# Four of eight channel chunks of a long convolution on ScalarE and GpSimd in place of two on TensorE

## The chip, the cores and the metric

The kernel runs on one core of one Trainium2 chip. Its time is device time in microseconds (us) for one launch. The engines are named as the profile does: PE is TensorE, DVE is VectorE, ACT is ScalarE, POOL is GpSimd, SP is SyncE.

## The reference, cut to what matters

Two transformer blocks in float32 on 256 tokens of width 2048. The change lies in the first block, in one of its two branches: a gated, causal, depthwise convolution of 31 taps over 1024 channels. The other branch, latent attention, is computed from the same product with `w_in`, and both are joined in front of `w_out`.

```python
z = h @ w_in[l]
conv_in, q_lat, kv_lat, k_rope = z[..., :c1], z[..., c1:c2], z[..., c2:c3], z[..., c3:]
a, g = jnp.split(conv_in, 2, axis=-1)
u = a * jax.nn.sigmoid(g)
u = causal_depthwise_conv(u, conv_w[l], conv_b[l])      # 31 taps, each channel by itself
u = jax.nn.silu(layernorm(u, conv_ln_g[l], conv_ln_b[l]))
...
attn = causal_attention(q_full, k_full, v)
mix = jnp.concatenate([rmsnorm(u, conv_out_norm[l]), rmsnorm(attn, attn_out_norm[l])], axis=-1) @ w_out[l]
```

## The kernel before, in words

Activations lie channel-major: 128 channels on the partitions, 256 tokens along the row. The 1024 channels of the convolution are eight such chunks. `ar` is one large tile of 88 chunks of 256 numbers that holds nearly all intermediate results; Z1, U1 and so on are first chunks in it.

**Weights.** Every product with a weight matrix keeps float32 precision by a split. SP loads a raw tile of four blocks of 128 rows by 512 columns. ACT rounds half of it at a time to `w_hi` (line 423), DVE subtracts that from the raw half and so makes `w_lo` (line 429), and PE multiplies both (lines 740 and 743). Such a half is called a unit here. ACT may be four units ahead of PE, since `w_hi` has four buffers; DVE follows ACT, and PE follows DVE. When PE has all of a group of columns, ACT copies half of the result (line 465) and DVE adds the other half (line 570) and scales it (line 581).

**Stages around the change.** In order: `conv_in` (the convolution's input and gate, four groups of columns), `latents` (three groups; 24 units, the last eight of 640 columns), `uq` and `ukv` (the attention's projections), the rotary tables, the attention with eight heads, and then `w_out`. Each engine runs a program written out by hand in the order of these stages. Between units a generator called `filler` may add a piece of other work: `turn` calls `next(filler)` once behind each unit's split, from the fifth unit of a stage on.

**The convolution before.** DVE's filler is `conv_steps` (line 1116): it multiplies four chunks of input and gate (line 1119), then does one tap of four chunks for each unit, 31 times; then the same for the other four chunks, of which it does only two, since `CV` is 6. A tap is one instruction per chunk, y += w * shifted u (line 1134). What is left of the filler runs in one piece behind the rotary embedding, ahead of the attention. The last two chunks go to PE: ACT makes 62 diagonal matrices of 128x128 in the tile `tx` (`diag_act`, line 1149), and PE multiplies each with the shifted input and sums the 31 taps in PSUM (`long_conv_pe`, line 1158), between the rotary products (lines 1088 and 1090) and the attention (lines 1205 and 1208). In `conv_norms_dve`, which DVE runs between the heads, the two sums get their bias (line 1792), and then the layer norm begins.

**GpSimd before** computes nothing: it sets constants, starts small loads, and in `column_pool` (lines 1434 and 1436) turns one row of scales into columns, by way of HBM, for the last two groups of `ukv`.

Of the kernel before, what the change touches and what calls it, by code (L numbers as in the profile page):

```python
# [20 lines left out]
ACT = mybir.ActivationFunctionType  # L21
# [3 lines left out]
P = 128  # L25
# [119 lines left out]
def build(nc, A, out):  # L145
    with ExitStack() as ctx:
# [968 lines left out]

        def conv_steps(dve):
            for k in range(2):
                dve.wait_ge(u_sig, k + 1)
                nc.vector.tensor_tensor(ar[:, U1 + 4 * k:U1 + 4 * k + 4, :], ar[:, Z1 + 4 * k:Z1 + 4 * k + 4, :],
                                        ar[:, Z1 + 8 + 4 * k:Z1 + 12 + 4 * k, :], ALU.mult).then_inc(u_done, 1)  # L1120
                dve.wait_ge(u_done, k + 1)
                yield
                mine = range(4 * k, min(4 * k + 4, CV))
                for s in range(CONV_K):
                    if s:

                        dve.wait_ge(tap1, 4 * k * CONV_K + len(mine) * s)
                    for c in mine:
                        y, u = ar[:, Z1 + c, :], ar[:, U1 + c, :]
                        w = col("conv_w", c * CONV_K + CONV_K - 1 - s)  # L1130
                        if s == 0:
                            nc.vector.tensor_scalar(y, u, w, col("conv_b", c), ALU.mult, ALU.add).then_inc(tap1, 1)
                        else:
                            nc.vector.scalar_tensor_tensor(y[:, s:T], u[:, 0:T - s], w, y[:, s:T],  # L1134
                                                           ALU.mult, ALU.add).then_inc(tap1, 1)
                    yield


        CV = CC - 2
        diag = tx[:].rearrange("p c t -> p (c t)").rearrange("p (n k) -> p n k", k=P)  # L1140
        diag_done, conv_pe = sem("diag_done"), sem("conv_pe")

        def diag_act(act):

            act.wait_ge(products, AHEAD_P + G["w_out"].p0)
            act.wait_ge(aux_loaded, 16 * N_AUX)
            for c in range(CV, CC):
                for s in range(CONV_K):
                    nc.scalar.activation(diag[:, (c - CV) * CONV_K + s, :], ident[:], ACT.Copy,
                                         scale=col("conv_w", c * CONV_K + CONV_K - 1 - s)).then_inc(diag_done, 1)  # L1150
# [1036 lines left out]
```

## Time and profile before

| what | value |
|---|---|
| median of 3 runs | 2773.63 us (2773.52 to 2780.64) |
| the profiled execution | 2775.24 us, its span 2773.5 us |
| PE busy | 2583.9 us, 93% |
| DVE busy | 1687.7 us, 61% |
| ACT busy | 1278.5 us, 46% |
| POOL busy | 19.3 us, 1% |
| mean granted clock of PE | 0.957 |

The rows of the trace that the prediction uses stand in a section below. In a row of the timeline the first number is the start in us from the span's beginning, the second how long it took; `x4` means four instructions merged in one row; in brackets stands how long the engine had been idle before, and what ended that. A line number is one of the kernel before. A row of instructions that follow each other closely shows a little more than the distance from start to start, since the end of one lies over the start of the next.

### The profile page before, as it was taken

The numbers are of one execution on the slowest core, as the hardware profiler recorded it, in microseconds if no ns is written. First come the engines' busy times: TensorE is split into PE (matmuls) and PEld (weight loads), VectorE is DVE, ScalarE is ACT, GpSimd is POOL, SyncE is SP. The second block draws the span as 40 slices with busy tenths as digits, with TensorE's granted clock in tenths as the row PEclk, the third lists the DMA queues.
The fourth block names the chain that finished last, engine by engine and source line by source line (L and its number), as shares of the span: only waits on it lengthen the run. The fifth ranks groups of instructions, "written<-read, shape, count | busy, mean of one in ns | idle before, by whom it ended". The sixth has DMA issues, their size and how long they took to land.

```text
span 2773.5 us, 36912 instructions
## 1 busy us (share of the span) xinstructions
PE 2583.9 (93%) x14342; PEld 2222.7 (80%) x14342; DVE 1687.7 (61%) x2185; ACT 1278.5 (46%) x1646; POOL 19.3 (1%) x40
## 2 busy tenths in 40 slices
PE   6999597999999999979999878899799999999997
PEld 5878386888888888868878557788688888888886
DVE  5899565665565644455685435376676676675454
ACT  4445555544444444454444422355454444444342
POOL 0000000000000000000010000000000000000000
PEclk9999699999999999999999858999999999999999
DMA  6553053555555555535565300155356555655563
GB/s 205 174 152 107 0 168 121 183 193 185 187 191 184 194 183 182 185 129 177 194 198 195 116 0 1 40 166 185 120 162 194 183 193 184 191 187 189 166 207 121
DMA packets 235786, 436.15 MB, mean 157 GB/s; under 512 B 14232, under 2 KB 32680, under 8 KB 235552
## 3 DMA queue, kind: packets, MB, share of 16 engines
q1 hardware_dynamic: 232368, 424.02, 47.3%
q0 software_dynamic: 2160, 6.44, 0.7%
q10 hardware_dynamic: 1152, 4.19, 0.4%
q8 instruction: 76, 1.25, 0.2%
q14 instruction: 30, 0.25, 0.0%
HBM read 432.51 MB, written 3.69 MB: 157 GB/s over the span
## 4 chain that ended last, share of the span: by engine, by line
PE 87%; DVE 8%; ACT 3%; issue 2%; DMA 1%; DVEq 0%; SPq 0%; ACTq 0%
PE ps L740 50%; PE ps L743 25%; DVE w_lo L429 2%; PE ps L1372 1%; DVE ar L1134 1%; PE ps L1158 1%; PE ps L1352 1%; PE ps L1729 1%; PE ps L726 1%; PE ps L728 1%; PE ps L729 1%; PE ps L1726 1%; PE ps L1205 1%; PE ps L977 1%; PE ps L1720 1%
## 5 line engine op out<-in xcount | busy, mean ns | idle before, releaser
L740 PE MATMUL ps<-x,w_hi 128*128 128x512 f32 x4704 | 1495.6, 400 | 67.4 <-DVE x L878 28.3
L429 DVE TENSOR_TENSOR w_lo<-w_raw,w_hi 128x1024 fp32r<-128x1024 f32 (+3 forms) x820 | 986.3, 1208 | 782.5 <-ACT w_hi L423 780.4
L423 ACT ACTIVATE w_hi<-w_raw 128x1024 fp32r<-128x1024 f32 (+3 forms) x820 | 852.5, 1045 | 1003.9 <-PE ps L743 942.6
L743 PEld LDWEIGHTS ps<-x,w_lo 128*128 128x128 f32 x4704 | 892.3, 190 | 210.9
L743 PE MATMUL ps<-x,w_lo 128*128 128x256 f32 x4704 | 931.3, 280 | 0.0
L740 PEld LDWEIGHTS ps<-x,w_hi 128*128 128x128 f32 x4704 | 725.1, 191 | 73.8 <-issue 54.9
L740 PE MATMUL ps<-h,w_hi 128*128 128x512 f32 x1408 | 443.4, 396 | 5.0 <-DVE w_lo L429 5.0
L743 PEld LDWEIGHTS ps<-h,w_lo 128*128 128x128 f32 x1408 | 264.7, 188 | 62.2
L743 PE MATMUL ps<-h,w_lo 128*128 128x256 f32 x1408 | 276.9, 278 | 0.0
L740 PEld LDWEIGHTS ps<-h,w_hi 128*128 128x128 f32 x1408 | 214.6, 189 | 6.0 <-DVE w_lo L429 5.8
L465 ACT ACTIVATE half<-ps 128x512 f32<-128x512 f32 x182 | 106.6, 592 | 108.4 <-PE ps L743 108.4
L1134 DVE SCALAR_TENSOR_TENSOR ar<-ar,cols 128x255 f32<-128x255 f32 (+29 forms) x180 | 73.5, 464 | 0.8
L1372 PE MATMUL ps<-ar,ident_s 16*128 16x256 f32 x96 | 39.0, 582 | 14.0 <-ACT ar L1624 7.3
L570 DVE TENSOR_TENSOR ar<-half,ps 128x512 f32<-128x512 f32 (+3 forms) x62 | 40.4, 666 | 9.2 <-ACT half L465 8.9
L1372 PEld LDWEIGHTS ps<-ar,ident_s 16*128 16x128 f32 x96 | 27.1, 291 | 22.5 <-issue 8.6
L863 ACT ACTIVATE x<-xt,cols 128x256 fp32r<-128x256 f32 x80 | 34.8, 497 | 20.2 <-DVE xt L1991 20.2
L1654 ACT ACTIVATE tx<-ps 128x1024 f32<-128x1024 f32 x12 | 12.3, 1024 | 53.2 <-PE ps L1720 53.2
L570 DVE TENSOR_TENSOR up<-half,ps 128x512 f32<-128x512 f32 x44 | 30.1, 684 | 10.9 <-ACT half L465 10.9
L878 DVE SCALAR_TENSOR_TENSOR x<-xt,cols,x 128x256 fp32r<-128x256 f32 x80 | 34.1, 481 | 3.8 <-ACT x L863 3.8
L570 DVE TENSOR_TENSOR gate<-half,ps 128x512 f32<-128x512 f32 x44 | 30.0, 684 | 10.5 <-ACT half L465 10.5
L740 PE MATMUL ps<-xq,w_hi 128*128 128x512 f32 x72 | 26.4, 436 | 7.2 <-DVE w_lo L429 6.3
L619 DVE TENSOR_TENSOR h<-up,h 128x256 f32 (+1 forms) x88 | 31.4, 421 | 2.3 <-ACT h L511 2.3
(295 smaller groups left out, 1634.0 us busy)
## 6 DMA issues: line engine op xcount, KB each, us to landing
w_raw<-in_w_gate SPq DMA_DIRECT2D x88, 1024.0 KB, 5.2
w_raw<-in_w_up SPq DMA_DIRECT2D x88, 1024.0 KB, 5.2
w_raw<-in_w_down SPq DMA_DIRECT2D x88, 1024.0 KB, 5.1
w_raw<-in_w_in SPq DMA_DIRECT2D x80, 1024.0 KB, 5.1
w_raw<-in_w_out SPq DMA_DIRECT2D x32, 1024.0 KB, 5.1
w_raw<-in_w_xkv SPq DMA_DIRECT2D x8, 1024.0 KB, 5.1
w_raw<-in_w_uq SPq DMA_DIRECT2D x18, 256.0 KB, 3.6
w_raw<-in_w_ukv SPq DMA_DIRECT2D x16, 256.0 KB, 4.1
```

The source lines that it names most:

```text
L423: nc.scalar.activation(w_hi[:, u % HIS, 0:ks.stop - ks.start, cs], w_raw[:, slot(g, j), ks, cs], ACT.Copy)\
L429: nc.vector.tensor_tensor(w_lo[:, slot(g, j), ks, cs], w_raw[:, slot(g, j), ks, cs], w_hi[:, u % HIS, 0:ks.stop - ks.start, cs].bitcast(F3 ...
L465: nc.scalar.activation(half[:, c:c + n, h], banks[:, :, h], ACT.Copy).then_inc(half_out, 1)
L570: nc.vector.tensor_tensor(dst(c, n)[:, :, h], half[:, c:c + n, h], banks[:, :, T + h.start:T + h.stop], ALU.add)\
L619: nc.vector.tensor_tensor(chunk(h2[:, :, 1, :], m, 4, i), up[:, m, :], chunk(h2[:, :, 0, :], m, 4, i).bitcast(F32), ALU.subtract).then_inc ...
L726: nc.tensor.matmul(bank, x(k)[:, 0, tok], w_h(k, slice(0, W)), start=(n == 0 and k == 0), stop=False)
L740: nc.tensor.matmul(bank, w_h(k, cs), x(k).rearrange("p a n -> p (a n)"), start=(n == 0 and k == 0), stop=False)
L743: ins = nc.tensor.matmul(bank[:, T:2 * T], w_l(k, cs), x(k)[:, 0, :], start=False, stop=(final and k == ks.stop - 1))
L863: ins = nc.scalar.activation(x2[:, first + c, 0, :], src(c), ACT.Copy, scale=gain(c))
L878: ins = nc.vector.scalar_tensor_tensor(x2[:, first + c, 1, :], src(c), gain(c), hi, ALU.mult, ALU.subtract)
L1134: nc.vector.scalar_tensor_tensor(y[:, s:T], u[:, 0:T - s], w, y[:, s:T], ALU.mult, ALU.add).then_inc(tap1, 1)
L1372: return nc.tensor.matmul(ps[:, bank, hh * T:(hh + 1) * T], ident[0:16, h:h + 1].to_broadcast([16, P]), rows, start=True, stop=True)
```

## The change

Chunks 4 to 7 leave DVE and PE. For each tap from the second on, ACT multiplies the four shifted chunks by their weights (`conv_products`, 120 instructions) into one of two buffers of four chunks in `ar`, and GpSimd adds the buffer to its running sum in one instruction of 128 x 4 x (256 - s) (`conv_pool`, 30 adds). GpSimd also multiplies input and gate of these chunks, and does the first tap with the bias. ACT's products are its filler in `latents`, `uq` and `ukv`; from the third step on each waits until GpSimd has used the buffer (semaphore `tap2`). DVE keeps chunks 0 to 3 as they were. The diagonals, PE's convolution and the bias rows go. `column_pool` now stands inside GpSimd's loop, before the 26th add. The layer norm waits for both sums.

```diff
+        CV = CC - 4
         def conv_steps(dve):
-            for k in range(2):
-                dve.wait_ge(u_sig, k + 1)
-                nc.vector.tensor_tensor(ar[:, U1 + 4 * k:U1 + 4 * k + 4, :], ar[:, Z1 + 4 * k:Z1 + 4 * k + 4, :],
-                                        ar[:, Z1 + 8 + 4 * k:Z1 + 12 + 4 * k, :], ALU.mult).then_inc(u_done, 1)
-                dve.wait_ge(u_done, k + 1)
+            dve.wait_ge(u_sig, 1)
+            nc.vector.tensor_tensor(ar[:, U1:U1 + CV, :], ar[:, Z1:Z1 + CV, :],
+                                    ar[:, Z1 + 8:Z1 + 8 + CV, :], ALU.mult).then_inc(u_done, 1)
+            dve.wait_ge(u_done, 1)
+            yield
+            for s in range(CONV_K):
+                if s:
+                    dve.wait_ge(tap1, CV * s)
+                for c in range(CV):
+                    y, u = ar[:, Z1 + c, :], ar[:, U1 + c, :]
+                    w = col("conv_w", c * CONV_K + CONV_K - 1 - s)
+                    if s == 0:
+                        nc.vector.tensor_scalar(y, u, w, col("conv_b", c), ALU.mult, ALU.add).then_inc(tap1, 1)
+                    else:
+                        nc.vector.scalar_tensor_tensor(y[:, s:T], u[:, 0:T - s], w, y[:, s:T],
+                                                       ALU.mult, ALU.add).then_inc(tap1, 1)
                 yield
-                mine = range(4 * k, min(4 * k + 4, CV))
-                for s in range(CONV_K):
-                    if s:
-                        dve.wait_ge(tap1, 4 * k * CONV_K + len(mine) * s)
-                    for c in mine:
-                        y, u = ar[:, Z1 + c, :], ar[:, U1 + c, :]
-                        w = col("conv_w", c * CONV_K + CONV_K - 1 - s)
-                        if s == 0:
-                            nc.vector.tensor_scalar(y, u, w, col("conv_b", c), ALU.mult, ALU.add).then_inc(tap1, 1)
-                        else:
-                            nc.vector.scalar_tensor_tensor(y[:, s:T], u[:, 0:T - s], w, y[:, s:T],
-                                                           ALU.mult, ALU.add).then_inc(tap1, 1)
-                    yield
-        CV = CC - 2
-        diag = tx[:].rearrange("p c t -> p (c t)").rearrange("p (n k) -> p n k", k=P)
-        diag_done, conv_pe = sem("diag_done"), sem("conv_pe")
-        def diag_act(act):
-            act.wait_ge(products, AHEAD_P + G["w_out"].p0)
-            act.wait_ge(aux_loaded, 16 * N_AUX)
+        u_hi, prod2, tap2 = sem("u_hi"), sem("prod2"), sem("tap2")
+        prods_at = [57, 76]
+        def conv_products(act):
+            act.wait_ge(u_hi, 1)
+            for s in range(1, CONV_K):
+                if s > 2:
+                    act.wait_ge(tap2, s - 1)
+                for c in range(CV, CC):
+                    nc.scalar.activation(ar[:, prods_at[s % 2] + c - CV, s:T], ar[:, U1 + c, 0:T - s], ACT.Copy,
+                                         scale=col("conv_w", c * CONV_K + CONV_K - 1 - s)).then_inc(prod2, 1)
+                yield
+        def conv_pool(pool):
+            pool.wait_ge(cols_loaded, 16)
+            pool.wait_ge(u_sig, 2)
+            pool.wait_ge(group_out, G["conv_in"].g0 + 3)
+            nc.gpsimd.tensor_tensor(ar[:, U1 + CV:U1 + CC, :], ar[:, Z1 + CV:Z1 + CC, :],
+                                    ar[:, Z1 + 8 + CV:Z1 + 8 + CC, :], ALU.mult).then_inc(u_hi, 1)
+            pool.wait_ge(u_hi, 1)
             for c in range(CV, CC):
-                for s in range(CONV_K):
-                    nc.scalar.activation(diag[:, (c - CV) * CONV_K + s, :], ident[:], ACT.Copy,
-                                         scale=col("conv_w", c * CONV_K + CONV_K - 1 - s)).then_inc(diag_done, 1)
-        def long_conv_pe(pe):
-            pe.wait_ge(u_done, 2)
-            for c in range(CV, CC):
-                for s in range(CONV_K):
-                    n = (c - CV) * CONV_K + s
-                    pe.wait_ge(diag_done, n + 1)
-                    last = nc.tensor.matmul(ps[:, c - CV, s:T], diag[:, n, :], ar[:, U1 + c, 0:T - s],
-                                            start=(s == 0), stop=(s == CONV_K - 1))
-            last.then_inc(conv_pe, 1)
+                ins = nc.gpsimd.tensor_scalar(ar[:, Z1 + c, :], ar[:, U1 + c, :], col("conv_w", c * CONV_K + CONV_K - 1),
+                                              col("conv_b", c), ALU.mult, ALU.add)
+                ins.then_inc(*((tap2, 1) if c == CC - 1 else (pool_init, 1)))
+            pool.wait_ge(pool_init, CC - CV - 1)
+            for s in range(1, CONV_K):
+                if s == 26:
+                    column_pool(pool, 0, rs_kv, "kv")
+                y = ar[:, Z1 + CV:Z1 + CC, s:T]
+                pool.wait_ge(tap2, s)
+                pool.wait_ge(prod2, (CC - CV) * s)
+                nc.gpsimd.tensor_tensor(y, y, ar[:, prods_at[s % 2]:prods_at[s % 2] + CC - CV, s:T], ALU.add).then_inc(tap2, 1)
+        pool_init = sem("pool_init")
...
-            dve.wait_ge(conv_pe, 1)
-            for c in range(CV, CC):
-                nc.vector.tensor_scalar(ar[:, Z1 + c, :], ps[:, c - CV, 0:T], col("conv_b", c), None, ALU.add)\
-                    .then_inc(tap1, 1)
-            dve.wait_ge(tap1, CV * CONV_K + CC - CV)
+            dve.wait_ge(tap1, CV * CONV_K)
+            dve.wait_ge(tap2, CONV_K)
-            column_pool(pool, 0, rs_kv, "kv")
+            conv_pool(pool)
-            run_("latents")
+            filler = conv_products(act)
+            run_("latents", filler)
-            run_("uq", stat=["q", "kv"])
+            run_("uq", filler, stat=["q", "kv"])
-            run_("ukv")
+            run_("ukv", filler)
-            diag_act(act)
+            finish(filler)
-            long_conv_pe(pe)
```

How the order moves, at three places. ACT, at the start of stage `latents` (`w_hi` is the split, `half` the copy of a finished group; L1150 are the new products):

```order
-L423 ACTIVATE w_hi<-w_raw 128x1024 x7
-L465 ACTIVATE half<-ps 128x512 x2
-L423 ACTIVATE w_hi<-w_raw 128x1024 x5
-L423 ACTIVATE w_hi<-w_raw 128x2x320 x3
-L465 ACTIVATE half<-ps 128x512 x2
-L423 ACTIVATE w_hi<-w_raw 128x2x320 x5
+L423 ACTIVATE w_hi<-w_raw 128x1024
+L1150 ACTIVATE ar<-ar,cols 128x255 x4
+L423 ACTIVATE w_hi<-w_raw 128x1024
+L1150 ACTIVATE ar<-ar,cols 128x254 x4
```

Behind each split now stand four products.

DVE, behind the taps of chunks 0 to 3, in stages `uq` and `ukv` (`w_lo` is the split, L570 and L581 finish a group):

```order
 L1134 SCALAR_TENSOR_TENSOR ar<-ar,cols 128x226 x4
 L429 TENSOR_TENSOR w_lo<-w_raw,w_hi 128x1024
-L1119 TENSOR_TENSOR ar<-ar 128x1024
 L429 TENSOR_TENSOR w_lo<-w_raw,w_hi 128x512
-L1132 TENSOR_SCALAR ar<-ar,cols 128x256 x2
-L429 TENSOR_TENSOR w_lo<-w_raw,w_hi 128x1024
-L570 TENSOR_TENSOR ar<-half,ps 128x512 x2
-L1134 SCALAR_TENSOR_TENSOR ar<-ar,cols 128x255 x2
+L429 TENSOR_TENSOR w_lo<-w_raw,w_hi 128x1024
+L570 TENSOR_TENSOR ar<-half,ps 128x512 x2
 L429 TENSOR_TENSOR w_lo<-w_raw,w_hi 128x512
 L581 TENSOR_TENSOR ar<-ar,rs_x 128x1024
```

The multiplication of chunks 4 to 7 and the taps of chunks 4 and 5 are gone from between the splits; the same happens with the 48 taps that stood ahead of the attention.

POOL, from its last early loads on, first before, then with the change (`rs_d` and `rs_col` are the scales that go through HBM; `ar` is read and written; L1173 are the adds, one per tap):

```order
L1850 DMA causal_s<-in_causal 128x384
L1851 DMA rope_s<-in_rope_m 128x384
L1434 DMA rs_d<-ar 16x1x16
L1436 DMA rs_col<-rs_d 128x2x1
L1434 DMA rs_d<-rs_x 16x1x16
```

```order
L1862 DMA causal_s<-in_causal 128x384
L1863 DMA rope_s<-in_rope_m 128x384
L1159 ISA
L1159 TENSOR_TENSOR ar<-ar 128x1024
L1163 TENSOR_SCALAR ar<-ar,cols 128x256 x4
L1173 TENSOR_TENSOR ar<-ar 128x4x255
L1173 TENSOR_TENSOR ar<-ar 128x4x254
```

Where the scales' way through HBM followed at once, now the multiplication, the first tap and 25 adds come first; five adds stand behind it.

## Rows read from the trace of the kernel before

**Rows 1.** The page's list of engines: busy time, share of the span, instructions.

```profile
PE 2583.9 (93%) x14342; PEld 2222.7 (80%) x14342; DVE 1687.7 (61%) x2185; ACT 1278.5 (46%) x1646; POOL 19.3 (1%) x40
```

**Rows 2.** Windows of the changed stages: busy us of each engine, PE clock, DMA share.

```profile
core 0: us, PE busy (x) PEld busy (x) DVE busy (x) ACT busy (x) POOL busy (x), PEclk, DMA share, GB/s
118.00:181.00 63.00, 62.22 (x348) 54.24 (x349) 61.88 (x114) 29.12 (x35) 0.00 (x0) 0.97 0.52 158
181.00:204.00 23.00, 16.76 (x86) 14.04 (x84) 20.72 (x42) 16.28 (x29) 0.52 (x1) 0.93 0.59 133
204.00:245.00 41.00, 36.89 (x184) 30.88 (x185) 40.76 (x59) 20.54 (x29) 0.74 (x1) 0.96 0.58 175
...
249.50:275.40 25.90, 25.90 (x130) 24.04 (x128) 24.73 (x54) 12.27 (x42) 0.00 (x0) 1.00 0.00 1
```

**Rows 3.** Timeline of VectorE in stage latents: start, us, instructions.

```profile
150.65 1.60 DVE L1134 SCALAR_TENSOR_TENSOR ar<-ar,cols 128x241 f32<-128x241 f32 x4
152.18 1.22 DVE L429 TENSOR_TENSOR w_lo<-w_raw,w_hi 128x1024 fp32r<-128x1024 f32 x1
153.31 1.60 DVE L1134 SCALAR_TENSOR_TENSOR ar<-ar,cols 128x240 f32<-128x240 f32 x4
```

**Rows 4.** Timeline of TensorE in stage latents.

```profile
149.72 0.63 PE L740 MATMUL ps<-x,w_hi 128*128 128x512 f32 x2
...
150.42 0.63 PE L740 MATMUL ps<-x,w_hi 128*128 128x512 f32 x2
```

**Rows 5.** Timeline of ScalarE in stage latents.

```profile
151.37 1.06 ACT L423 ACTIVATE w_hi<-w_raw 128x1024 fp32r<-128x1024 f32 x1 [1.79 <-PE ps L743]
154.10 1.06 ACT L423 ACTIVATE w_hi<-w_raw 128x1024 fp32r<-128x1024 f32 x1 [1.66 <-PE ps L743]
```

**Rows 6.** Critical chain around the convolution on TensorE: start, us, what.

```profile
248.51 1.03 PE ps L1090 x4
249.53 25.21 PE ps L1158 x124
```

**Rows 7.** Timeline of VectorE around the start of the attention.

```profile
253.84 0.42 DVE L1104 TENSOR_TENSOR ar<-ar 128x256 f32<-128x256 f32 x1
254.18 21.05 DVE L1134 SCALAR_TENSOR_TENSOR ar<-ar,cols 128x249 f32<-128x249 f32 x48
...
280.74 0.87 DVE L1792 TENSOR_SCALAR ar<-ps,cols 128x256 f32<-128x256 f32 x2
```

**Rows 8.** Groups of VectorE from 209 to 249 us: count, busy us, mean ns.

```profile
L1134 DVE SCALAR_TENSOR_TENSOR ar<-ar,cols 128x226 f32<-128x226 f32 (+6 forms) x15 | 6.4, 472 | 0.0
...
L1119 DVE TENSOR_TENSOR ar<-ar 128x1024 f32<-128x1024 f32 x1 | 1.2, 1221 | 0.0
L1132 DVE TENSOR_SCALAR ar<-ar,cols 128x256 f32<-128x256 f32 x2 | 0.7, 409 | 0.0
```

**Rows 9.** Timeline of ScalarE: four scaled copies in a row.

```profile
180.90 1.69 ACT L863 ACTIVATE xq<-ar,cols 128x256 fp32r<-128x256 f32 x4
```

**Rows 10.** Timeline of ScalarE: the diagonals.

```profile
243.56 18.21 ACT L1149 ACTIVATE tx<-ident_s,cols 128x128 f32<-128x128 f32 x62
```

**Rows 11.** Timeline of GpSimd at the start: constants set.

```profile
0.74 0.20 POOL L1844 MEMSET ones<- 128x128 f32 x1 [0.29 <-POOLq L2178]
...
1.07 0.10 POOL L1847 MEMSET zsel<- 128x1 f32 x1
```

**Rows 12.** Timeline of GpSimd: the scales that go through HBM.

```profile
202.94 0.52 POOL L1434 DMA_DIRECT2D rs_d<-ar  x1 [199.32 <-DVE ar L1022]
207.35 0.74 POOL L1436 DMA_DIRECT2D rs_col<-rs_d  x1 [3.90 <-DMA rs_d<-ar]
```

**Rows 13.** Timeline of TensorE behind an idle stretch in stage uq.

```profile
203.96 0.92 PE L740 MATMUL ps<-xq,w_hi 128*128 128x512 f32 x2 [3.10 <-DVE w_lo L429]
...
205.10 1.06 PE L740 MATMUL ps<-xq,w_hi 128*128 128x512 f32 x2
...
206.38 1.05 PE L740 MATMUL ps<-xq,w_hi 128*128 128x512 f32 x2
```

## Prediction

> **What bounds the kernel now.** The page's list of engines comes first [rows 1]: TensorE (PE) is busy for 93% of the span, GpSimd (POOL) for 1%. That mean hides the stage at hand, so the second view is the table of windows, cut where the stages change [rows 2]. The reader is to see two numbers beside each other: from 118 to 181 us (stage `latents`) PE is busy 62.22 of 63 us and VectorE (DVE) 61.88. Both are full. From 204 to 245 us DVE has 40.76 of 41, PE only 36.89: there DVE alone sets the pace. ScalarE (ACT) has room everywhere, 29.12 of 63 and 20.54 of 41.
>
> The timelines say how tight it is. DVE does a half-split and four taps for each unit and starts the next four taps 2.66 us later, at 153.31 after 150.65 [rows 3]. PE does a unit of four pairs, one every 0.70 us (149.72, 150.42) [rows 4], so 2.79 us. DVE has 0.13 us to spare per unit. ACT's splits come 2.73 us apart, and in between it waits 1.66 us for PE [rows 5]. Behind that stage, the chain of waits shows PE's convolution as one piece of 25.21 us from 249.53 [rows 6], and DVE's left-over taps fill the same time, 21.05 us from 254.18 [rows 7].
>
> **The change, part by part.** I write a saving with a minus, and count against the profiled execution (2775.2 us, span 2773.5); the median of the runs, 2773.6, is 1.6 below it.
>
> *PE's convolution goes.* It ends at 274.74, but the attention cannot move up by all of its 25.21 us: it also needs the rotary result on DVE, whose last row ends at 254.26 (253.84 and 0.42) [rows 7]. The left-over taps on DVE, which would be next, go too. The attention began some 0.6 us behind the convolution, at 275.4; now it can begin at 254.3: -21.1 us.
>
> *DVE is relieved between 209 and 245 us.* One multiplication (1.2 us), two first taps (0.7) and, of the 15 taps listed there, the 12 that belong to chunks 4 and 5 (at 0.38 us from start to start, four in 1.5; together 4.6) [rows 8]: 6.5 us. As DVE sets the pace there, -6.5 if it still does so afterwards. The two bias rows, 0.87 us ahead of the layer norm's sums [rows 7], go: -0.9.
>
> *The diagonals go.* ACT's 62 rows took 18.21 us from 243.56 [rows 10], ahead of PE in the same stretch: nothing beyond PE's convolution.
>
> *ACT's products.* Four scaled copies of 128x256 take 1.69 us in a row [rows 9]. With a split of 1.06 us [rows 5] a step takes 2.75 us against PE's 2.79. That fits into the waits for PE, and ACT is up to four units ahead; 20 steps fall into `latents`, eight into `uq`, two into `ukv`. The last eight units of `latents` have shorter splits for all engines, but products as long: I allow 0.2 us each, +1.6. They also stand ahead of a group's copies four times: at most 1.7 us each, half of that taken, +3. Both cost only where ACT sets the pace.
>
> *The scales' way through HBM.* It takes GpSimd 5.2 us, from 202.94 to 208.09 [rows 12], now in the middle of its loop. GpSimd's two buffers cover two steps of some 2.7 us, so nothing; without that cover up to 2 us.
>
> *GpSimd's adds.* No row shows one. Setting a constant took 204 ns for 128 numbers a partition and 98 for one [rows 11]: 0.84 ns a number and 0.1 us an instruction, for one pass, a write. An add reads twice and writes once. Its bounds are one pass and three; I take two and a half, since the two reads come through the same engine's program and the write can lie partly beside them. The 20 adds in `latents` have 982 numbers on average, the ten behind 922. One pass gives 0.92 and 0.87 us, three 2.57 and 2.42, my value 2.16 and 2.04. With the multiplication (2.25) and four first taps of two passes (0.53 each) GpSimd works 20 x 2.16 + 10 x 2.04 + 2.25 + 2.1 = 68 us; between 29 and 80 by the bounds.
>
> The Trainium skill, GPSIMD Engine Reference, section "Elementwise — side-by-side cycle accounting", gives 4497 ns for an add of 2048 float32 numbers; scaled to these sizes, an estimate, that is 2.16 and 2.02 us, and the whole sum the same as mine.
>
> *What an add costs DVE.* This decides, and no row shows it: in none of the changed stages does GpSimd compute. The bounds are nothing (the two engines do not disturb each other) and the whole add (while GpSimd works on SBUF, DVE, each of whose taps and splits here reads two operands from SBUF, stands still, and the other way round). I take the whole add: DVE has no gap there, so whatever the two must share falls on DVE's time in full, and the arithmetic leaves no room for a small share. A step of DVE would be 2.66 + 2.16 = 4.8 us against PE's 2.79. DVE's idle time in the three windows, 1.1 + 2.3 + 0.2 = 3.6 us [rows 2], takes up a little: 68 - 3.6 = +64.4 us.
>
> The Trainium skill, SBUF — State Buffer, section "Who interferes with whom", speaks against the change: a VectorE instruction with two SBUF inputs and a GpSimd instruction that reads SBUF exclude each other for a whole instruction. No run here shows it yet; by this rule alone the sum is the one that I take, by its absence that of the first rival.
>
> **The sum.** +64.4 - 21.1 - 6.5 - 0.9 = +35.9: 2811 us for the profiled execution, **2809 us** for the median. Three passes give 80 in place of 68, 2821. If PE, which would wait two of five us, falls to the lower clock level, it is slower still: behind an idle stretch of 3.10 us its pairs came 1.28 us apart (205.10, 206.38), not 0.70 [rows 13], 5.1 us a unit against DVE's 4.8, so up to +6. And where an add first waits for a half-split to end while ACT waits for the add, I allow 0.5 us a step, +15. That gives 2842 as the upper end.
>
> The break-even: savings of 28.5 us against 64.4 means that DVE may lose 44% of each add, about 1 us, before the kernel gets slower.
>
> **The rivals.**
>
> *The engines do not disturb each other* (faster). Then DVE keeps its 2.66 us a unit, PE its 2.79, and GpSimd's 2.16 us fits into a step. The savings stand: -21.1 - 0.9, and of the 6.5 us only the 4.1 by which PE was not busy from 204 to 245; ACT's +1.6 and +3 now count. -26.1 + 4.6 = -21.5: 2752, from 2748 to 2760. For it: the profile shows GpSimd idle, so nothing speaks of a disturbance either. Against it: three engines would work on one tile, `ar`, at once.
>
> *They share only in part.* If only the streaming collides and DVE's fixed time per instruction is free, or if most adds fall into DVE's waits, DVE loses about half, 32 us, against 28.5: +4, 2777, between 2762 and 2790. Nothing in the profile speaks for or against a half.
>
> *GpSimd's own pace.* Each step's products wait for the add two steps before. If an add takes over 2.79 us with no disturbance at all, the ring of product and add sets the pace. At 3.5 us, a pass more than my upper bound, 20 x 0.7 + 10 x 0.9 = +23 against -21.5: 2775. Against it: it needs more than three passes.
>
> **How the numbers follow.** Full exclusion, from 2790 to 2842, has 0.56; no disturbance 0.28; half 0.12; the slow ring 0.04. What a measurement of this kernel can tell from no change is 0.3%, 8.3 us. Faster by more than that: the first rival and a little of the half, 0.30. Slower: the forecast and a third of the half, 0.60. In between: 0.10. The first rival's chance is too large to leave out, so the range runs from its lower part to the forecast's upper end, 2748 to 2842; some 0.06 lies on each side. The likeliest case's own range is 2790 to 2842.
>
> **What would show it.** In the timeline of the changed kernel, DVE's taps and splits beside an add should be longer than 0.47 [rows 8] and 1.22 us [rows 3], or stand apart by the length of an add; the steps in `latents` should be near 4.8 us on ACT, DVE and PE alike; PE should have waits for `w_lo` there that it had not, and its granted clock should fall below 0.97. The attention should begin some 5 us behind PE's rotary products. GpSimd's adds should take some 2.2 us. The prediction is wrong if DVE's rows keep their length and spacing beside the adds; then the time is near 2752. It is wrong in size if an add takes under 1.2 us: then even full exclusion comes out near no change.

## The result, and the profile after

The changed kernel takes 2814.11 us (median of 4 runs, 2811.89 to 2816.96), the kernel before 2773.57 beside it (4 runs, 2773.32 to 2780.64). The ratio is 1.0145, with a 95% interval from 1.0131 to 1.0158: slower by 40.5 us. The profiled execution took 2813.8 us, its span 2812.0. The forecast was 2809 in a range from 2748 to 2842.

The page's list of engines answers to [rows 1]. GpSimd now works 104.1 us, and PE nearly as long as before, although 25.21 us of convolution have left it (its clock is lower, as the table behind shows):

```profile
PE 2579.3 (92%) x14218; PEld 2215.5 (79%) x14218; DVE 1719.8 (61%) x2120; ACT 1306.3 (46%) x1704; POOL 104.1 (4%) x75
```

The table of windows, with the columns of [rows 2]: stage `latents`, then what follows it up to 224 us.

```profile
118.00:181.00 63.00, 44.79 (x223) 38.41 (x224) 62.03 (x62) 40.35 (x74) 37.61 (x17) 0.86 0.32 104
181.00:224.00 43.00, 29.88 (x131) 24.84 (x129) 43.00 (x54) 21.51 (x45) 20.91 (x9) 0.80 0.30 86
```

In the first 63 us DVE is busy for 62.03, as before, but it finishes 62 instructions in that time where it finished 114. PE has fallen from 62.22 to 44.79 us, and its granted clock from 0.97 to 0.86. So DVE sets the pace, and its instructions have become longer. The timeline of VectorE shows which:

```profile
135.65 3.40 DVE L429 TENSOR_TENSOR w_lo<-w_raw,w_hi 128x1024 fp32r<-128x1024 f32 x1
138.98 9.93 DVE L1134 SCALAR_TENSOR_TENSOR ar<-ar,cols 128x247 f32<-128x247 f32 x4
148.83 1.21 DVE L429 TENSOR_TENSOR w_lo<-w_raw,w_hi 128x1024 fp32r<-128x1024 f32 x1
149.96 1.62 DVE L1134 SCALAR_TENSOR_TENSOR ar<-ar,cols 128x246 f32<-128x246 f32 x4
151.50 1.22 DVE L429 TENSOR_TENSOR w_lo<-w_raw,w_hi 128x1024 fp32r<-128x1024 f32 x1
...
157.98 1.28 DVE L570 TENSOR_TENSOR ar<-half,ps 128x512 f32<-128x512 f32 x2
```

Four taps that take 1.62 us at 149.96 took 9.93 just before, and a half-split 3.40 in place of 1.21. What GpSimd did meanwhile stands in its timeline:

```profile
133.06 15.57 POOL L1173 TENSOR_TENSOR ar<-ar 128x1020 f32<-128x1020 f32 x6
157.31 12.62 POOL L1173 TENSOR_TENSOR ar<-ar 128x996 f32<-128x996 f32 x5 [8.68 <-ACT ar L1150]
178.51 8.53 POOL L1173 TENSOR_TENSOR ar<-ar 128x976 f32<-128x976 f32 x3 [8.59 <-ACT ar L1150]
196.68 12.37 POOL L1173 TENSOR_TENSOR ar<-ar 128x964 f32<-128x964 f32 x5 [9.64 <-ACT ar L1150]
```

GpSimd adds in bursts. From 133.06 to 148.63 six adds run one behind the other; there DVE is slow. From 148.63 to 157.31 GpSimd waits for products, and there DVE has its old pace. Inside a burst the two engines alternate: the adds end at 143.76, 146.21 and 148.63 in the trace, the taps beside them at 144.03, 146.48 and 148.91. Each time one DVE instruction ends 0.27 us behind an add, and the next one is not through until the next add is.

The burst comes about like this. ScalarE and PE show the other half of it, in their timelines:

```profile
145.45 1.04 ACT L423 ACTIVATE w_hi<-w_raw 128x1024 fp32r<-128x1024 f32 x1
153.12 0.60 ACT L465 ACTIVATE half<-ps 128x512 f32<-128x512 f32 x1 [6.63 <-PE ps L743]
```

```profile
150.09 1.22 PE L740 MATMUL ps<-x,w_hi 128*128 128x512 f32 x2 [7.92 <-DVE w_lo L429]
```

ScalarE may be four units ahead of PE, so several adds find their products ready. While they run, DVE gets through one instruction for each add; a unit has five of them, so five adds are about one unit. PE then stands for 7.92 us, and behind that its first pairs take 1.22 us where they otherwise take 0.63. ScalarE stands for PE, and only then does GpSimd run out of products and let DVE go.

Which instructions of DVE are longer, the groups by line show, over the same work: 118 to 300 us in the changed kernel, 118 to 275 in the one before. After:

```profile
L1134 DVE SCALAR_TENSOR_TENSOR ar<-ar,cols 128x249 f32<-128x249 f32 (+23 forms) x96 | 82.5, 918 | 0.0
L429 DVE TENSOR_TENSOR w_lo<-w_raw,w_hi 128x1024 fp32r<-128x1024 f32 (+2 forms) x48 | 61.1, 1290 | 4.0 <-ACT w_hi L423 4.0
L581 DVE TENSOR_TENSOR ar<-ar,rs_x 128x1024 f32<-128x1024 f32 (+1 forms) x7 | 12.2, 1750 | 0.1
L570 DVE TENSOR_TENSOR ar<-half,ps 128x512 f32<-128x512 f32 (+1 forms) x18 | 11.3, 665 | 1.0 <-ACT half L465 1.0
```

Before:

```profile
L1134 DVE SCALAR_TENSOR_TENSOR ar<-ar,cols 128x249 f32<-128x249 f32 (+27 forms) x156 | 63.6, 461 | 0.8
L429 DVE TENSOR_TENSOR w_lo<-w_raw,w_hi 128x1024 fp32r<-128x1024 f32 (+2 forms) x48 | 51.4, 1085 | 2.7 <-ACT w_hi L423 2.7
L570 DVE TENSOR_TENSOR ar<-half,ps 128x512 f32<-128x512 f32 (+1 forms) x18 | 11.4, 668 | 0.3
L581 DVE TENSOR_TENSOR ar<-ar,rs_x 128x1024 f32<-128x1024 f32 (+1 forms) x7 | 8.3, 1183 | 0.1
```

The 96 taps had 63.6 x 96/156 = 39.1 us before and have 82.5 now: +43.4. The half-splits have +9.7, line 581 +3.9. That is 57 us together. Line 570 has the same length as before. It adds a half that lies in PSUM (`ps`); the three others read both operands from SBUF. Six of its 18 instructions lie wholly inside an add, such as the two at 157.98 us in the timeline above (that add runs from 157.31 to 160.28 us); these six take 672 to 684 ns.

Where along the kernel the time goes shows in the start of the n-th half-split, of which all kernels have 820. The table gives the start before, and how much later (or earlier, with a minus) it is in the changed kernel and in the experiments that follow:

| half-split | before, us | after | e1 | e2 | e3 | e4 | e5 | v1 | e6 |
|---|---|---|---|---|---|---|---|---|---|
| 41st | 136.3 | +15.2 | +3.4 | +4.1 | +39.0 | +7.2 | +7.0 | +1.0 | +15.9 |
| 65th | 209.7 | +54.4 | +3.2 | +3.9 | +59.7 | +27.0 | +28.3 | +1.2 | +54.2 |
| 79th, ahead of the attention | 242.3 | +55.2 | +0.9 | +7.2 | +59.7 | +26.4 | +27.8 | +0.6 | +55.6 |
| 81st, behind the attention | 356.8 | +39.0 | -17.6 | -8.3 | +58.3 | +8.6 | +9.2 | -5.2 | +33.0 |
| last | 2746.5 | +38.5 | -14.2 | -3.7 | +58.4 | +13.5 | +12.4 | -1.6 | +32.7 |

Two facts stand in the column "after". All of the loss, 55.2 us, arises in `latents`, `uq` and `ukv`. And of the 22 us forecast for PE's convolution and the bias rows, the 81st half-split sees only 55.2 - 39.0 = 16.2.

### The profile page after: what moved, and what is told of

Same layout as the page of the kernel before. It is cut to its first block, busy times and chain, and to the rows that moved or that the text cites. A ratio compares the mean times of both kernels' runs of the same rounds, so it can differ in the third digit from the quotient of the medians.

```text
span 2812.0 us, 36722 instructions
## 1 busy us (share of the span) xinstructions
PE 2579.3 (92%) x14218; PEld 2215.5 (79%) x14218; DVE 1719.8 (61%) x2120; ACT 1306.3 (46%) x1704; POOL 104.1 (4%) x75
## 4 chain that ended last, share of the span: by engine, by line
PE 84%; DVE 10%; ACT 3%; issue 1%; DMA 1%; DVEq 0%; SPq 0%; ACTq 0%
PE ps L740 49%; PE ps L743 24%; DVE ar L1134 3%; DVE w_lo L429 3%; PE ps L1387 1%; PE ps L1744 1%; PE ps L1367 1%; PE ps L1220 1%; PE ps L726 1%; PE ps L729 1%; PE ps L728 1%; PE ps L1741 1%; PE ps L977 1%; PE ps L1248 1%; PE ps L1735 1%
## 5 line engine op out<-in xcount | busy, mean ns | idle before, releaser
L1134 DVE SCALAR_TENSOR_TENSOR ar<-ar,cols 128x255 f32<-128x255 f32 (+29 forms) x120 | 92.5, 830 | 0.0
L1173 POOL TENSOR_TENSOR ar<-ar 128x1020 f32<-128x1020 f32 (+29 forms) x30 | 77.1, 2571 | 78.0 <-ACT ar L1150 76.3
L1150 ACT ACTIVATE ar<-ar,cols 128x255 f32<-128x255 f32 (+29 forms) x120 | 49.4, 485 | 5.5 <-POOL ar L1173 3.6
L570 DVE TENSOR_TENSOR ar<-half,ps 128x512 f32<-128x512 f32 (+3 forms) x62 | 40.3, 665 | 9.9 <-ACT half L465 9.9
L1387 PEld LDWEIGHTS ps<-ar,ident_s 16*128 16x128 f32 x96 | 27.3, 294 | 22.6 <-issue 8.6
L570 DVE TENSOR_TENSOR up<-half,ps 128x512 f32<-128x512 f32 x44 | 30.1, 684 | 10.9 <-ACT half L465 10.9
```

The costliest lines, as they stand in the source:

```text
L570: nc.vector.tensor_tensor(dst(c, n)[:, :, h], half[:, c:c + n, h], banks[:, :, T + h.start:T + h.stop], ALU.add)\
L1150: nc.scalar.activation(ar[:, prods_at[s % 2] + c - CV, s:T], ar[:, U1 + c, 0:T - s], ACT.Copy, scale=col("conv_w", c * CONV_K + CONV_K - 1 ...
L1173: nc.gpsimd.tensor_tensor(y, y, ar[:, prods_at[s % 2]:prods_at[s % 2] + CC - CV, s:T], ALU.add).then_inc(tap2, 1)
L1387: return nc.tensor.matmul(ps[:, bank, hh * T:(hh + 1) * T], ident[0:16, h:h + 1].to_broadcast([16, P]), rows, start=True, stop=True)
```

## The experiments

The theory: while GpSimd adds, DVE's instructions with two SBUF operands wait for the whole add. The rivals: the loss comes from the chain of products, buffers and adds, whatever the adds do; or from GpSimd's traffic to SBUF in general. Later two questions were added: whether the add is the wrong thing or GpSimd the wrong place (e5), and where the 6 us in the attention go (e6).

Four kernels ran on one chip, beside 17 runs of the kernel before with a median of 2772.81 us.

**e1_one_column.** The adds keep their number, order and waits, but add only the last column.

```diff
-                nc.gpsimd.tensor_tensor(y, y, ar[:, prods_at[s % 2]:prods_at[s % 2] + CC - CV, s:T], ALU.add).then_inc(tap2, 1)
+                one = ar[:, Z1 + CV:Z1 + CC, T - 1:T]
+                nc.gpsimd.tensor_tensor(one, one, ar[:, prods_at[s % 2]:prods_at[s % 2] + CC - CV, T - 1:T], ALU.add).then_inc(tap2, 1)
```

> The changed kernel with each of GpSimd's 30 adds cut to the last column of its four chunks; ScalarE's products, every wait and the order stay (the sums of chunks 4 to 7 are left out but for that column). Theory (VectorE and GpSimd exclude each other while an add runs): VectorE loses almost nothing, the savings stand, 2750 to 2762 us. Rival A (ScalarE's 120 products, which now stand ahead of its splits, and the waits for the two buffers hold the splits up): near the changed kernel, 2800 to 2814. It also tells whether the attention's first matmuls are slow without TensorE's convolution in front of them: if so, the stretch from the attention's start to w_out is some 6 us longer than before here too.

Measured: 2761.09 us (6 runs, 2755.62 to 2765.07), ratio to before 0.9955, interval 0.994 to 0.9971. Its window of `latents`:

```profile
118.00:181.00 63.00, 59.37 (x334) 51.22 (x335) 61.26 (x108) 58.44 (x114) 20.88 (x25) 1.00 0.50 151
```

All products and waits are there, and PE is back at 59.37 us and a clock of 1.00. So the loss hangs on the length of the adds, 2814.11 - 2761.09 = 53.0 us (52.3 when each is taken against the kernel before beside it). ScalarE is nearly full, 58.44 of 63, but in the table DVE is at most 3.4 us late, and 1.3 of these it already has at the 33rd half-split, where `latents` begins. The stretch that the expectation asks about, from the attention's first product to the first one with `w_out`, takes 74.8 us (253.65 to 328.44) where it took 71.5 (274.58 to 346.05): 3.3 us longer, and not 6. In the changed kernel it takes 77.2 us (307.92 to 385.07).

**e2_memsets.** Each add is replaced by three instructions that only write (768 numbers a partition each), with the same waits and about the same time on GpSimd.

```diff
-                nc.gpsimd.tensor_tensor(y, y, ar[:, prods_at[s % 2]:prods_at[s % 2] + CC - CV, s:T], ALU.add).then_inc(tap2, 1)
+                for k in range(3):
+                    ins = nc.gpsimd.memset(ar[:, 61:64, :], 0.0)
...
```

> The changed kernel with each add replaced by three settings of 768 numbers in a spare part of the same tile, some 0.75 us each, so that GpSimd writes SBUF about as long as an add lasts but reads nothing (the sums of chunks 4 to 7 are left out). Theory in its narrow form (it is GpSimd's reading that excludes VectorE's second operand): VectorE's taps and splits keep their length, 2750 to 2765 us. Theory in its wide form (any work of GpSimd on SBUF): VectorE's taps get longer as with the adds, 2795 to 2815. Rival A: 2800 to 2814 as well, but with VectorE's taps of their old length.

Measured: 2770.48 us (10 runs, 2765.01 to 2773.01), ratio 0.9986, interval 0.9975 to 0.9997. The taps of line 1134, in the view of one line (ns: shortest, median, longest):

```profile
L1134 DVE SCALAR_TENSOR_TENSOR ar<-ar,cols x120: 443/474/685, 95.1 to 213.2; 128x255 f32<-128x255 f32 x4, 128x254 f32<-128x254 f32 x4, 128x253 f32<-128x253 f32 x4, 128x252 f32<-128x252 f32 x4
```

The longest tap takes 685 ns, where the changed kernel has taps of 3102, and it does not lie beside a memset: the four taps over 600 ns stand at 128.6 to 132.2 us, beside GpSimd's first taps, which stay in this kernel and read SBUF. Of the 81 taps that lie mostly beside a memset none takes over 482 ns. GpSimd is busy for 50.55 us of the 63 in `latents`, more than in the changed kernel, and DVE does not feel it: writing alone doesn't stop it. The edit takes away reading and adding together; the runs do not part these two.

The kernel is 9 us slower than e1, and somewhat slower than expected. Two causes show in the traces. One is the scales' way through HBM, which stands in GpSimd's loop; the timelines of GpSimd and of ScalarE:

```profile
220.13 0.76 POOL L1455 DMA_DIRECT2D rs_col<-rs_d  x1 [3.88 <-DMA rs_d<-ar]
```

```profile
223.27 1.61 ACT L1150 ACTIVATE ar<-ar,cols 128x228 f32<-128x228 f32 x4 [4.30 <-POOL ar L1174]
```

GpSimd spends 5.2 us on it (215.70 to 220.89), and ScalarE then waits 4.30 us for a buffer, which it doesn't in e1. Between the 65th and the 73rd half-split the kernel falls back by 4.6 us. The other is the attention, from whose start to `w_out` it takes 77.9 us (259.88 to 337.76) where e1 takes 74.8; from the 20th to the 40th us of the attention the granted clock is 0.74 here and 0.80 in e1. Why the clock differs between these two is open.

**e4_half_columns.** The adds cover 128 columns of each chunk, 512 numbers in place of 904 to 1020.

```diff
-                nc.gpsimd.tensor_tensor(y, y, ar[:, prods_at[s % 2]:prods_at[s % 2] + CC - CV, s:T], ALU.add).then_inc(tap2, 1)
+                h = T // 2
+                nc.gpsimd.tensor_tensor(ar[:, Z1 + CV:Z1 + CC, h:T], ar[:, Z1 + CV:Z1 + CC, h:T],
+                                        ar[:, prods_at[s % 2]:prods_at[s % 2] + CC - CV, h:T], ALU.add).then_inc(tap2, 1)
```

> The changed kernel with each add cut to the second half of the columns, 128 x 4 x 128 (the first half of the sums of chunks 4 to 7 is left out). Theory: the cost goes with the length of the adds, about 1.25 us each in place of 2.4, so some 34 us less than the changed kernel: 2770 to 2790 us. Rival A: 2800 to 2814. Rival B (a fixed cost per handover, whatever the add's length): within 10 us of the changed kernel.

Measured: 2785.58 us (6 runs, 2782.55 to 2788.75), ratio 1.0039, interval 1.0026 to 1.0052. The cost goes with the length: 24.5 us above e1 where the full adds have 53.0. The adds of e1, e4 and the changed kernel, in the view of one line:

```profile
L1174 POOL TENSOR_TENSOR ar<-ar x30: 207/380/2014, 133.8 to 234.0; 128x4 f32<-128x4 f32 x30
```

```profile
L1174 POOL TENSOR_TENSOR ar<-ar x30: 1278/1455/2664, 132.4 to 259.4; 128x512 f32<-128x512 f32 x30
```

```profile
L1173 POOL TENSOR_TENSOR ar<-ar x30: 2147/2375/4884, 133.1 to 287.6; 128x1020 f32<-128x1020 f32 x1, 128x1016 f32<-128x1016 f32 x1, 128x1012 f32<-128x1012 f32 x1, 128x1008 f32<-128x1008 f32 x1
```

The shortest ones give the price of an add: (1278 - 207) / 508 = 2.1 ns for a number and 0.2 us for the instruction. By these an add of 962 numbers, the mean of the 30, takes 2.23 us, and all 30 take 66.8; the rows of the changed kernel add up to 77.1 us, so some 10 us of them are waits of GpSimd for DVE. On a straight line between the medians of e1 and e4, an estimate, the time of before is met by adds of 380 + 1075 x 11.7/24.5 = 890 ns: with longer ones the kernel loses.

**e3_before_adds.** The kernel before, with 30 adds of the same sizes on GpSimd that nothing waits for, on chunks of `ar` that nobody reads.

```diff
+        idle_adds = sem("idle_adds")
...
+            pool.wait_ge(u_sig, 2)
+            nc.gpsimd.memset(ar[:, 57:64, :], 0.0).then_inc(idle_adds, 1)
+            for s in range(1, CONV_K):
+                pool.wait_ge(idle_adds, s)
+                y = ar[:, 57:61, s:T]
+                nc.gpsimd.tensor_tensor(y, y, ar[:, 60:64, s:T], ALU.add).then_inc(idle_adds, 1)
+            pool.wait_ge(idle_adds, CONV_K)
```

> The kernel before, with 30 adds of 128 x 4 x (256 - s) on GpSimd over spare chunks, started with the second sigmoid and waiting for nothing but each other; no products, nobody waits for them but the scales' way through HBM. Theory: the adds take 2.4 to 2.5 us each, one VectorE instruction passes between two of them, so VectorE does some 30 instructions (16 us of work) in 74 us and loses 55 us: 2820 to 2835 us. Rival A and any rival by which only the data flow of the change costs: 2774, no change.

Measured: 2830.53 us (4 runs, 2830.21 to 2833.71), ratio 1.0205, interval 1.0186 to 1.0224. The timelines of GpSimd (from 118 to 190 us, which holds 26 of the 30 adds) and of VectorE (from 130 to 146 us, which holds three taps of each four):

```profile
126.56 66.15 POOL L1858 TENSOR_TENSOR ar<-ar 128x1020 f32<-128x1020 f32 x26
```

```profile
129.47 7.59 DVE L1134 SCALAR_TENSOR_TENSOR ar<-ar,cols 128x249 f32<-128x249 f32 x3
136.99 3.32 DVE L429 TENSOR_TENSOR w_lo<-w_raw,w_hi 128x1024 fp32r<-128x1024 f32 x1
140.22 7.40 DVE L1134 SCALAR_TENSOR_TENSOR ar<-ar,cols 128x248 f32<-128x248 f32 x3
```

Thirty adds that have nothing to do with the kernel's data cost it 57.7 us. One add takes 66.15 / 26 = 2.54 us from start to start, and three taps 7.5 us (129.47 to 136.99): one DVE instruction for each add, over and over. Neither the products nor the changed order is needed for the loss.

Four more kernels ran on another chip, beside 15 runs of the kernel before with a median of 2773.11 us. The changed kernel itself was one of them.

**after_again.** No edit.

> The changed kernel itself, beside the three others on the same chip: 2812 to 2816 us.

Measured: 2815.69 us (4 runs, 2812.24 to 2816.23), ratio 1.0149, interval 1.0133 to 1.0164.

**e5_adds_on_dve.** All arithmetic of chunks 4 to 7 that GpSimd did goes to VectorE; ScalarE keeps the products.

```diff
-                nc.gpsimd.tensor_tensor(y, y, ar[:, prods_at[s % 2]:prods_at[s % 2] + CC - CV, s:T], ALU.add).then_inc(tap2, 1)
+                nc.vector.tensor_tensor(y, y, ar[:, prods_at[s % 2]:prods_at[s % 2] + CC - CV, s:T], ALU.add).then_inc(tap2, 1)
+                yield
...
-            conv_pool(pool)
+            column_pool(pool, 0, rs_kv, "kv")
...
+            conv_hi_dve(dve)
+            filler = both(filler, conv_adds(dve))
```

> The changed kernel, with all of GpSimd's arithmetic (the multiplication, the first taps and the 30 adds of chunks 4 to 7) given to VectorE; ScalarE's products stay, and the scales' way through HBM is back at the start of GpSimd's program. VectorE gets 30 adds of some 1.1 us, 1.2 and 1.5 us more, so about 36 us of work of its own, where the adds on GpSimd cost the changed kernel 56 us against the kernel with one-column adds. Theory (an add on GpSimd takes its whole 2.4 us from VectorE): VectorE does the same add in half the time that it loses to it, so this is faster than the changed kernel, 2770 to 2785 us, steps in latents of some 3.8 us. Rival (the cost lies in the chain of products, adds and buffers, whoever adds): no faster than the changed kernel, 2805 or more.

Measured: 2787.63 us (5 runs, 2783.58 to 2789.16), ratio 1.0047, interval 1.0033 to 1.0061. That is 28 us faster than the changed kernel beside it, though 2.6 us above the upper end of what was expected. The timeline of VectorE in `latents`:

```profile
140.66 1.61 DVE L1134 SCALAR_TENSOR_TENSOR ar<-ar,cols 128x246 f32<-128x246 f32 x4
142.20 1.19 DVE L1170 TENSOR_TENSOR ar<-ar 128x1008 f32<-128x1008 f32 x1
143.32 1.21 DVE L429 TENSOR_TENSOR w_lo<-w_raw,w_hi 128x1024 fp32r<-128x1024 f32 x1
144.45 1.61 DVE L1134 SCALAR_TENSOR_TENSOR ar<-ar,cols 128x245 f32<-128x245 f32 x4
```

The step is 144.45 - 140.66 = 3.79 us, as expected, and even. DVE does the add in 1.12 us (142.20 to 143.32). Against e1, the kernel with the adds on DVE takes 26.5 us more (the multiplication and the first taps included, which it has on DVE too), and the one with the adds on GpSimd 53.0: the work that was handed away to relieve DVE takes twice as much of DVE's time as doing it there. And even so this kernel is slower than the one before, which had only two of these four chunks on DVE: an add of 1.12 us replaces two taps of 0.38 us each.

**e6_busy_pe.** The changed kernel, with 12 products on PE whose results nobody reads, between the rotary products and the attention.

```diff
             rope_pe(pe)
+            for _ in range(12):
+                nc.tensor.matmul(ps[:, 0, 0:T], rope_m[:, 0, :], ar[:, U1, :], start=True, stop=True)
```

> The changed kernel, with 12 products on TensorE whose results nobody reads (rotary matrix times a chunk of u, about 5 us) between the rotary products and the attention, where TensorE otherwise waits 4.87 us for VectorE. Theory (without the convolution in front, TensorE comes to the attention from an idle stretch at the lower clock, and that costs 4 to 6 us): the first pairs of 256 columns 0.63 us apart in place of 1.15, the first head 3 us shorter, 2808 to 2811 us where the changed kernel has 2814. Rival (the attention's loss is due to its other engines, for example layer-norm work that now falls there): the pairs may be shorter but the time is the same or up to 1 us longer, 2814 to 2815.

Measured: 2812.66 us (4 runs, 2807.98 to 2813.38), ratio 1.0142, interval 1.0127 to 1.0158. The timelines of TensorE at the start of the attention, first of the changed kernel, then of this one:

```profile
302.02 1.03 PE L1090 MATMUL ps<-ar,rope_s 128*128 128x256 f32 x4
307.92 0.77 PE L1220 MATMUL ps<-ar 128*128 128x128 f32 x2 [4.87 <-DVE ar L1104]
308.61 0.79 PE L1223 MATMUL ps<-ar 64*128 64x128 f32 x2
309.34 1.22 PE L1220 MATMUL ps<-ar 128*128 128x256 f32 x2
```

```profile
302.41 1.03 PE L1090 MATMUL ps<-ar,rope_s 128*128 128x256 f32 x4
303.27 5.34 PE L2110 MATMUL ps<-ar,rope_s 128*128 128x256 f32 x24
308.45 0.38 PE L1220 MATMUL ps<-ar 128*128 128x128 f32 x2
308.76 0.48 PE L1223 MATMUL ps<-ar 64*128 64x128 f32 x2
309.18 0.70 PE L1220 MATMUL ps<-ar 128*128 128x256 f32 x2
```

The windows of the first 19 us of the attention, again of the changed kernel and of this one:

```profile
307.90:326.90 19.00, 16.83 (x45) 10.41 (x46) 10.04 (x18) 4.78 (x18) 0.00 (x0) 0.56 0.00 0
```

```profile
308.40:327.40 19.00, 15.55 (x57) 10.03 (x57) 13.56 (x26) 6.99 (x21) 0.00 (x0) 0.82 0.00 1
```

Behind an idle stretch of 4.87 us the first pairs take 0.77, 0.79 and 1.22 us; behind work nobody needs, 0.38, 0.48 and 0.70, as behind the convolution in the kernel before:

```profile
274.58 0.38 PE L1205 MATMUL ps<-ar 128*128 128x128 f32 x2
275.31 0.70 PE L1205 MATMUL ps<-ar 128*128 128x256 f32 x2
```

The granted clock of the stretch is 0.56 in the one and 0.82 in the other. In the table the step from the 79th to the 81st half-split is -16.2 us in the changed kernel and 33.0 - 55.6 = -22.6 here. So in this execution the missing 6 us in the attention are the clock: nothing else was put in. In the whole time it shows less. The medians are 3.0 us apart and the runs overlap (2807.98 to 2813.38, and 2812.24 to 2816.23), and the median is a little above what was expected. The profiled execution, 2807.98, is the fastest of the four by 4.4 us, and only it can be looked into; that the other three gain as much in the attention is not shown.

**v1**, a try at a kernel that beats both, with nothing on GpSimd. DVE keeps chunks 0 to 3; from the eighth tap on ScalarE makes their products and DVE adds all four in one instruction. In the time that this frees DVE takes taps of chunk 4, and later of 5 and 6; PE has 50 taps in place of 62.

```diff
+        FROM = 7
+        ON_DVE = {4: CONV_K, 5: 25, 6: 18, 7: 0}
...
+                nc.vector.tensor_tensor(y, y, ar[:, prods_at[s % 2]:prods_at[s % 2] + 4, s:T], ALU.add).then_inc(add1, 1)
+                tap(dve, 4, n)
...
+        ON_PE = [(c, s) for c in (7, 6, 5) for s in range(ON_DVE[c], CONV_K)]
```

> A version from these findings, nothing on GpSimd: VectorE keeps chunks 0 to 3, but from the seventh tap on their products are made on ScalarE and VectorE adds all four in one instruction (about 1.1 us instead of four taps in 1.53 us); in the time this frees it takes one more tap of chunk 4, and then taps of chunks 5 and 6. TensorE keeps 50 diagonal taps in place of 62, VectorE has no left-over taps ahead of the attention. Theory: steps in latents stay within 0.1 us of 2.7, TensorE's convolution falls from 25 to some 20 us and keeps the clock up for the attention: 2766 to 2771 us. Rival: ScalarE, nearly full in latents with products (58 of 63 us in the kernel with one-column adds), now waits for VectorE and sets the pace: 2774 to 2785.

Measured: 2777.78 us (11 runs, 2771.44 to 2779.04), ratio 1.0011, interval 1.0002 to 1.002. The timelines of VectorE and of TensorE:

```profile
152.24 1.16 DVE L1158 TENSOR_TENSOR ar<-ar 128x964 f32<-128x964 f32 x1
153.31 0.47 DVE L1129 SCALAR_TENSOR_TENSOR ar<-ar,cols 128x248 f32<-128x248 f32 x1
153.70 1.22 DVE L429 TENSOR_TENSOR w_lo<-w_raw,w_hi 128x1024 fp32r<-128x1024 f32 x1
154.84 1.16 DVE L1158 TENSOR_TENSOR ar<-ar 128x960 f32<-128x960 f32 x1
```

```profile
249.73 20.38 PE L1203 MATMUL ps<-ar,tx 128*128 128x256 f32 x100
```

Its steps came as expected: 2.60 us a unit on DVE, 20.38 us of convolution on PE, and the 81st half-split 5.2 us earlier than before. But the whole time isn't lower. In the profiled execution (2774.2 us) 3.6 of the 5.2 us are lost again behind the 508th half-split, at 1837 us, in stages that are the same in both kernels, and the median of the runs is another 3.6 above that execution. Some 2.2 of the 3.6 us go between the 549th and the 561st half-split, where the granted clock is 0.85 (1950.8 to 2019.2 us) and was 0.90 before (1955.5 to 2021.7); why it falls there is open. The time lies in the rival's range, but not for the rival's reason, since the steps in `latents` hold. This version doesn't beat the kernel before, and no other tried here that computes all of the output does.

## Why the prediction was right

**What an add costs DVE** decided, and it was taken nearly right: the whole add, where no row of before showed one. e1 and e4 tie the loss to the adds' length, e3 to the adds alone, e2 to more than writing. By the prices found under e4, an estimate, it is nine tenths of an add: the adds of the changed kernel take 60.6 us more than those of e1 (66.8 - 6.2), and its 79th half-split comes 54.3 us later; in e3 that half-split is 59.7 us late for adds of 66.8. That fits the turns inside a burst, where a tap that takes 0.46 us alone ends 0.27 us behind the add. The rivals with no disturbance, a half, or the ring as the pace fall for this kernel.

The cost at the end of `ukv` was forecast at 64.4 - 6.5 = 57.9 us, and the 79th half-split is 55.2 us late. That the two lie so close is in part luck, since several terms were off in opposite ways: GpSimd's work is 74.4 us (66.8 for the adds by these prices, 2.40 and 5.2 as traced) where 68 was forecast, DVE's relief was smaller in e1 (below), and DVE lost nine tenths of an add and not all of it.

The Trainium skill, SBUF — State Buffer, section "Who interferes with whom", has this rule: a VectorE instruction with two SBUF inputs contends with a GpSimd instruction that reads SBUF, not with one that only writes, and one with at most one SBUF input, outside VectorE's two-port modes, doesn't contend. All three parts agree with the rows here: taps of up to 3102 ns beside adds, none over 482 beside the memsets of e2, and six instructions of line 570 beside adds at 672 to 684 ns, with 689 as its longest before.

**How long an add takes** was worked out as 2.5 passes, 2.04 to 2.16 us. By the prices under e4 it is 2.14 to 2.27 for the same sizes, 0.1 us more; the median row, 2.375, holds waits of GpSimd for DVE too. The multiplication took 2.40 us for 2.25. The four first taps were mis-sized, 5.2 us for 2.1; they fell into the start of `latents`. **The scales' way through HBM** cost nothing in the changed kernel, as forecast: it took 2.65 us there (258.04 to 260.69), and ScalarE had no wait behind it. In e2 it took 5.2 us and cost ScalarE 4.3, over the 2 us that were allowed.

**The shape of the loss** was wrong. The forecast had even steps of 4.8 us on ACT, DVE and PE. There are bursts instead, in which DVE moves on by one instruction for each add, and pauses in which it runs undisturbed. The sum is nearly the same, since DVE pays once for each add in either case. The margin of 15 us for the handover between the two wasn't used.

**ACT's products fit**, as forecast: in e1, where the adds are too short to disturb DVE much, DVE is at most 3.4 us late, against 4.6 allowed. **The relief of DVE**, -6.5 us, can't be told from the adds in the changed kernel; e1, where it stands alone, gains only 3.2 - 0.9 = 2.3 us of it between the 65th and the 79th half-split.

**PE's convolution** gave at first what was forecast, -21.1 us. The attention starts at 307.92 us, where it started at 274.58, 33.3 us late behind a delay of 55.2: -21.9. (The prediction put its old start at 275.4, 0.8 us too late.) Then some 6 us are lost again inside the attention, and this step is missing in the prediction; the -0.9 us of the bias rows, which also fall there, can't be told apart. The convolution had kept PE busy up to the attention's first product; without it PE comes from an idle stretch, at the lower of its two clock levels (a granted clock of 0.50 from 307.9 to 317.5 us, which is 1.2 GHz). e6 shows it, in its profiled execution, by putting work there. The prediction did speak of the low clock, but for `latents`, up to +6; there it can't be told apart, as DVE sets the pace.

**The sum**: +35.9 us were forecast between the profiled executions, and 2813.8 - 2775.2 = 38.6 were measured there (40.5 between the medians). The terms are 55.2 for 57.9 and -16.2 for -22.0; the 39.0 us that they make are 38.5 by the last half-split.

**The break-even**, an add of about 1 us, came out at some 0.9 on the straight line between e1 and e4.

## What to carry to other kernels

Before moving work to an idle engine, ask what it shares with the engine that is to be relieved: here an add on GpSimd that reads SBUF took most of its length from a full VectorE. The 30 adds cost 53.0 us, 1.8 us each, where VectorE does the same add in 1.12 us and all four taps in 1.53. Where both are needed, give GpSimd its work while VectorE's instructions have an operand in PSUM or VectorE waits anyway, and keep that work to writes; here this is seen for line 570 and in e2, and no kernel was built on it. And when a block of TensorE work goes away, look at what it was doing for the clock of the work behind it, since a stretch without work in its place can cost part of the gain.

## What the runs showed of the hardware

- Beside GpSimd's adds VectorE's instructions with two SBUF operands took strict turns with them, one instruction each. In e3 an add came every 2.54 us; its own price is 2.24 us for these sizes, so some 0.3 us of each turn were left to VectorE. In the changed kernel such turns made bursts of up to six adds out of an even pipeline, with pauses in which VectorE had its old pace.
- A stretch of 4.87 us without work in front of the attention made the stretch from its first product to its first transposition 9.7 us long (307.92 to 317.61) where it was 6.3 before (274.58 to 280.88); with 12 products without use in front it was 6.3 again (308.45 to 314.75).
- GpSimd's multiply-and-add with two column operands took 0.93 to 1.77 us (four in the changed kernel) for 256 numbers, waits for VectorE included, where an add of as many would take 0.74 by the prices found above (0.2 + 256 x 2.1 ns, an estimate). Beside them the taps of e2 took 606 to 685 ns.
